# Eight gate blocks and six z blocks of the last piece stand inside its two state-space chunks

## The chip, the cores and the metric

One core of one Trainium2 chip runs one program. The metric is the device time in microseconds of one execution; several executions are timed and their median is given. One further execution is taken with the hardware profiler, and all rows of the profile below are of that one.

## What is computed

One inference step of a decoder layer for 512 prompt tokens and 8 sequences of 4 sampled tokens. Two branches run on the normed input, an RG-LRU and a Mamba-2 state-space (SSD) branch; they are merged by sigmoid gates, and a mixer of 16384 experts (PEER) follows. Of the reference this matters here:

```python
h = rmsnorm(x, norm_mix)
rg_x, rg_gate, ssd_z, ssd_xbc, ssd_dt, merge = split(h @ w_in)
...
acum = cumsum(dts * A, axis=2)                       # per chunk of 128 tokens
decay = exp(where(mask, acum_i - acum_j, -inf))
wgt = einsum(Cs, Bs) * decay * dts
y_intra = einsum(wgt, xs)
S = einsum(exp(last - acum) * dts * xs, Bs)
h_next = exp(last) * h + S
y_inter = einsum(Cs, h) * exp(acum)
y = y_intra + y_inter + ssd_d * xs
y = y * silu(ssd_z)
y_b = rmsnorm(y, ssd_norm) @ w_ssd_out
g_a, g_b = split(merge)
x = x + (sigmoid(g_a) * y_a + sigmoid(g_b) * y_b) @ w_out
x = x + peer(rmsnorm(x, norm_ffn), ...)              # 128 gathered rows of u and of v a token
```

## The kernel before

The tokens are cut into three pieces (class Piece): chunk 0; chunk 1 with the 32 sampled tokens; chunks 2 and 3, 256 columns wide. A piece goes through its dense work in one order: the xBC blocks with their convolution, the SSD chunks, the gate blocks of g_b (`gb`), the 16 z blocks, then the output projections and the expert queries. A block is one 128 x 1024 slice of a weight matrix (512 KB) times the piece's columns, eight matmuls. The slices come in a fixed order through a ring of four (`wring`), refilled by DMAs that SP issues.

The expert part of the tokens runs beside the dense work of the next piece. It is cut into groups of 32 tokens and each group into 32 slots. In a slot GpSimd gathers a row of u and a row of v for each partition (rings of 4 and 8 places), VectorE takes a dot product (`dot`, line 1759), and every fourth slot TensorE adds a quad of v rows (`values`, line 803). At certain slots VectorE works out the indices of the next group (`route_keys`, `route_pairs`, `route_rows`), TensorE sums a group's values in one bank of PSUM (`total`, bank F_BANK) and VectorE adds them to the tokens (`flush`, line 1810). A table of due slots (`due_slots`, from the weights in `dense_steps`) says for each dense step up to which slot the slots are issued behind it; all engines follow the same table, each in its own program order. From group 9 on only expert work is left (the wide part, from about 1640 us), and it runs at the pace of the gathers.

An SSD chunk (`ssd_chunk`) has a head and four steps g = 0 to 3, eight heads each, handled as two halves. In a step:
- TensorE makes the decay rows of a half (`acum_rows`, line 562), the intra product of a half (`intra`, line 615), the pair sums of the next step (`decay_sums`, line 545), the state product (line 662) and the next step's inter product (`inter`, line 601).
- ScalarE makes the decays of a half (`decays`: four Relu on the rows in PSUM, line 1025, and one exponential, line 1031), and in `scaled_by_head` multiplies x by its head factor (line 1013) and, after `inter`, the state (line 1018); then it takes the exponential of the pair sums (`eas`, line 1052).
- VectorE makes the weights of a half (line 1529) from the decays, y from both products (lines 1567, 1572, 1581) and the new state (line 1584).

`acum_rows` waits until the Relu before it has read its bank. In chunk 0 two gate blocks already stand in each step, in the totals' bank (`gate_b`, line 506), and VectorE does the scaling there; with the sampled tokens of piece 1 one gate block stands at each sequence. In piece 2 the eight gate blocks (ScalarE: Tanh, line 1273) and the sixteen z blocks (ScalarE: Silu, line 1284; VectorE: lines 1900 and 1902) come one after another behind chunk 3 in two alternating banks (`unit`, line 493), each z block followed by a matmul that adds up the squares (line 513).

## Time and profile before

| | |
|---|---|
| median of 3 runs | 2299.59 us (2299.22 to 2300.23) |
| the profiled execution, its span | 2320.7 us |
| mean granted TensorE clock | 0.838 of full speed |
| busy: TensorE, VectorE, GpSimd, ScalarE | 73%, 66%, 40%, 26% of the span |
| DMA, mean over the span | 344 GB/s |
| chunk 2, first matmul | 1020.4 us |
| chunk 3, first matmul | 1072.4 us |
| first gate block of piece 2 | 1127.9 us |
| z block 6 of piece 2 | 1190.4 us |
| wide part | from about 1640 us |

The profiled execution is given by its span, from the first to the last instruction; it is 21 us longer than the median of the runs. The last five rows are places on the span, which the sections below refer to.

### The profile page before, as it was taken

What the parts mean: (1) busy time and instruction counts of PE and PEld (TensorE: products, weight loads), DVE (VectorE), ACT (ScalarE), POOL (GpSimd) and SP (SyncE); (2) the same over time, 40 slices, a digit from 0 to 9 for tenths busy, and PEclk for the clock granted to TensorE, in tenths of its full rate; (3) what the DMA queues carried; (4) which work ended last, traced back from release to release, by engine and by line L of the source; (5) the groups of instructions that cost most, each with busy time, mean ns of one, the idle gap of its engine ahead of it and who ended that gap; (6) DMA issues with size and microseconds to landing.
All of it is one profiled execution on the core that took longest, in us unless ns stands there. A gap on an engine that the chain in (4) does not pass through costs nothing.

```text
span 2320.7 us, 30868 instructions
## 1 busy us (share of the span) xinstructions
PE 1685.3 (73%) x10511; PEld 1161.4 (50%) x10511; DVE 1524.1 (66%) x4016; ACT 593.3 (26%) x1758; POOL 929.9 (40%) x840
## 2 busy tenths in 40 slices
PE   7899977686798889887999889996534433443444
PEld 7799977532686776665677667663100000000000
DVE  4534168877578536876656776535379778877865
ACT  4436155400145123445323341111011000010001
POOL 0000001155534553544454455566544544454442
PEclk9999999768899999998999999998656566666566
DMA  6487768399999999986899899998999999999996
GB/s 242 127 263 253 254 198 282 93 342 406 399 397 389 394 409 347 328 336 216 318 387 351 338 391 379 399 379 310 402 422 422 421 421 421 419 410 412 414 411 265
DMA packets 181932, 798.73 MB, mean 344 GB/s; under 512 B 20976, under 2 KB 21232, under 8 KB 147856
## 3 DMA queue, kind: packets, MB, share of 16 engines
q0 software_dynamic: 119808, 570.48, 62.6%
q1 hardware_dynamic: 59616, 219.33, 26.0%
q10 hardware_dynamic: 2352, 6.95, 1.0%
q8 instruction: 85, 1.39, 0.2%
q14 instruction: 71, 0.58, 0.1%
HBM read 779.81 MB, written 12.14 MB: 341 GB/s over the span
## 4 chain that ended last, share of the span: by engine, by line
PE 21%; DMA 15%; DVE 9%; issue 5%; POOL 3%; ACT 1%; another core or an unknown queue 1%; POOLq 0%; DVEq 0%; ACTq 0%
PE ps L493 10%; DMA s_wr<-in_uv,s_gidx 5%; PE ps L820 4%; DMA s_exr<-in_uv,s_gidx 3%; PE ps L803 2%; DMA s_scr<-in_uv,s_gidx 2%; PE ps L476 2%; DMA s_hT<-in_uv,s_gidx 2%; DVE s_exr L1759 1%; DMA s_xr<-in_uv,s_gidx 1%; DMA s_exr<-in_v,s_gidxT 1%; DVE s_wr L1759 1%; DMA s_hnr<-in_uv,s_gidx 1%; PE ps L562 1%
## 5 line engine op out<-in xcount | busy, mean ns | idle before, releaser
L493 PE MATMUL ps<-s_hnr,s_wr 128*128 128x256 f32 (+2 forms) x3968 | 677.8, 329 | 50.2 <-ACT s_hist_p L985 25.4
L493 PEld LDWEIGHTS ps<-s_hnr,s_wr 128*128 128x128 f32 x3968 | 606.4, 196 | 130.3 <-issue 79.8
L1361 POOL DMA_INDIRECT s_exr<-in_u,s_gidx x288 | 315.1, 1094 | 805.9 <-DVE s_act_z L1759 419.8
L1759 DVE CUSTOM_DVE_ANT_0 s_exr<-s_exr,s_tbg 128x1024 f32<-128x1024 f32 x407 | 491.1, 1221 | 182.9 <-DMA s_exr<-in_u,s_gidx 117.1
L1373 POOL DMA_INDIRECT s_exr<-in_v,s_gidxT x256 | 276.3, 1079 | 201.1 <-issue 80.5
L820 PE MATMUL ps<-s_exr,s_sw 128*32 128x512 f32 x476 | 158.0, 1050 | 168.9 <-DVE s_sw L1788 168.9
L1406 POOL DMA_INDIRECT s_exr<-in_uv,s_gidx x119 | 141.6, 1190 | 150.5 <-PE ps L820 122.0
L803 PE MATMUL ps<-s_exr,s_zb 128*32 128x512 f32 x1072 | 153.1, 659 | 34.7 <-DMA s_exr<-in_v,s_gidxT 24.8
L1181 ACT ACTIVATE s_gth<-s_g 128x4 f32<-128x4 f32 x64 | 13.2, 206 | 617.7 <-DVE s_g L1777 617.7
L1454 DVE SCALAR_TENSOR_TENSOR s_scr<-s_scr,s_par 128x128 f32<-128x128 f32 (+2 forms) x288 | 122.0, 426 | 48.5 <-ACT s_scr L991 40.6
L820 PEld LDWEIGHTS ps<-s_exr,s_sw 128*32 128x32 f32 x476 | 25.2, 159 | 249.0 <-DVE s_sw L1788 196.1
L820 PE MATMUL ps<-s_scr,s_sw 128*32 128x512 f32 x160 | 89.1, 1044 | 62.7 <-DVE s_sw L1788 62.7
L820 PE MATMUL ps<-s_wr,s_sw 128*32 128x512 f32 x152 | 86.1, 1053 | 59.1 <-DVE s_sw L1788 59.1
L476 PE MATMUL ps<-s_xr,s_wr 128*128 128x128 f32 (+2 forms) x768 | 124.7, 320 | 0.7 <-DMA s_wr<-in_wstream 0.4
L476 PEld LDWEIGHTS ps<-s_xr,s_wr 128*128 128x128 f32 x768 | 112.5, 191 | 19.0 <-issue 10.2
L493 PE MATMUL ps<-s_xr,s_wr 128*128 128x128 f32 (+2 forms) x640 | 99.0, 309 | 3.4 <-DMA s_wr<-in_wstream 1.8
L493 PEld LDWEIGHTS ps<-s_xr,s_wr 128*128 128x128 f32 x640 | 90.1, 193 | 12.7 <-issue 6.8
L820 PE MATMUL ps<-s_xr,s_sw 128*32 128x512 f32 x80 | 71.2, 1045 | 31.0 <-DVE s_sw L1788 23.4
L820 PE MATMUL ps<-s_hT,s_sw 128*32 128x512 f32 x80 | 71.1, 1044 | 30.4 <-DVE s_sw L1788 30.4
L820 PE MATMUL ps<-s_hnr,s_sw 128*32 128x512 f32 x76 | 68.1, 1052 | 31.4 <-DVE s_sw L1788 31.4
L803 PEld LDWEIGHTS ps<-s_exr,s_zb 128*32 128x32 f32 x1072 | 32.7, 116 | 114.0 <-issue 110.9
L1759 DVE CUSTOM_DVE_ANT_0 s_scr<-s_scr,s_tbg 128x1024 f32<-128x1024 f32 x40 | 48.7, 1224 | 52.8 <-DMA s_scr<-in_uv,s_gidx 52.4
(321 smaller groups left out, 2678.3 us busy)
## 6 DMA issues: line engine op xcount, KB each, us to landing
s_wr<-in_wstream SPq DMA_DIRECT2D x360, 512.0 KB
s_tbg<-s_h2e ACTq DMA_DIRECT2D x36, 128.0 KB
s_exr<-in_u,s_gidx POOLq DMA_INDIRECT x288
s_exr<-in_v,s_gidxT POOLq DMA_INDIRECT x268
s_xr<-in_sample_h_in SPq DMA_DIRECT2D x8, 512.0 KB
s_scr<-in_sample_h_in SPq DMA_DIRECT2D x8, 512.0 KB
out_sample_h_out<-s_xr SPq DMA_DIRECT2D x8, 512.0 KB
out_sample_h_out<-s_scr SPq DMA_DIRECT2D x8, 512.0 KB
```

The costliest lines, as they stand in the source:

```text
L476: last = pe.matmul(ps[:, 4, 0:pc.n], wring[:, slot, k, :], rhs[:, k, :], start=kk == 0 and k == 0, stop=kk == 1 and k == KT - 1)
L493: last = pe.matmul(ps[:, o % 2, 0:n], wring[:, slot, k, :], rhs[:, k, :], start=k == 0, stop=k == KT - 1)
L562: last = pe.matmul(ps[:, 0, k * CH:(k + 1) * CH], dac[:, h:h + 1].to_broadcast([P, P]), tri, start=True, stop=True)
L803: last = pe.matmul(ps[GT * c:GT * (c + 1), V_BANK + h, :], ZB[:, i % 2, 31 * t + 31:31 * t + 63], v[:, 512 * h:512 * (h + 1)], start=quad ...
L820: last = pe.matmul(ps[GT * c:GT * (c + 1), bank + h, :], sw[:, q % 2, GT * c:GT * (c + 1)], v, start=quad == 0, stop=quad == SLOTS // 4 - 1)
L1181: act.activation(gth[:, cols], g3[:, cols], ACT.Tanh, scale=GELU_S).then_inc(quad_th, 1)
L1361: pool.indirect_dma_start(uring[n % URING], None, a["u"], bass.IndirectOffsetOnAxis(ap=gidx[:, i % 2, s:s + 1], axis=0)).then_inc(u_in[n % ...
L1373: pool.indirect_dma_start(vring[n % VRING], None, a["v"], bass.IndirectOffsetOnAxis(ap=gidxT[:, i % 3, t:t + 1], axis=0)).then_inc(v_in[n ...
L1406: pool.indirect_dma_start(xring[k], None, a["uv"], bass.IndirectOffsetOnAxis(ap=gidx[:, i % 2, s:s + 1], axis=0)).then_inc(x_in[k], 16)
L1454: ins = dve.scalar_tensor_tensor(out=acc, in0=row[:, k:k + pc.convn], scalar=pcol(weights, blk, k), in1=acc, op0=ALU.mult, op1=ALU.add)
L1759: dve.tensor_tensor_reduce(out=u, in0=u, in1=tbg[:, i % 2, :], scale=1.0, scalar=0.0, op0=ALU.mult, op1=ALU.add, accum_out=act_z[:, i % 2, ...
```

## The change

Only the last piece's order changes in its work. Chunk 2 takes one gate block in each of its four steps. Chunk 3 takes the other four gate blocks in step 0 (two inside, two behind it) and z blocks 0 to 5 in steps 1 to 3, two a step. All of them go through the totals' bank (`beside`), which holds one block at a time: a block waits until ScalarE has read the one before (`beside_kept`) and until VectorE has flushed the last total. Z blocks 6 to 15 follow behind chunk 3 as before. An early z block is gated with Tanh in place of Silu, so ScalarE reads it twice (Tanh and a copy), VectorE makes the product in two operations, ScalarE squares it, VectorE adds the squares up and multiplies by the norm's gain. The buffers for it are those of the final norm's gain (`nf`, loaded later) and of the dt weights. The fills get due slots of their own; flushes are placed ahead of the next fill (`flush_slots`); the first tile's final norm comes one group later (`NORM_SLOT`). On ScalarE the decays of the second half are moved from the start of a step to the end of the step before, ahead of the slots, in chunks 1 to 3.

```diff
...
+        self.fill = {c: [[] for _ in range(NG)] for c in chunks}
+        if len(chunks) == 2:
+            self.fill[chunks[0]] = [[("gb", g)] for g in range(NG)]
+            self.fill[chunks[1]] = [[("gb", NG + k) for k in range(4)]] + \
+                [[("z", 2 * g + k) for k in range(2)] for g in range(NG - 1)]
+        elif not samples:
+            self.fill[chunks[0]] = [[("gb", 2 * g), ("gb", 2 * g + 1)] for g in range(NG)]
...
-        out += [(("ssd", c, 0), 9.0)] + [(("ssd", c, g + 1), 7.0 + gates) for g in range(NG)]
+        out += [(("ssd", c, 0), 9.0)]
+        for g in range(NG):
+            fills = [(("fill", c, g, k), unit) for k in range(len(pc.fill[c][g]))]
+            out += fills[0:2] + [(("ssd", c, g + 1), 7.0)] + fills[2:]
...
+            def beside(pc, u):
+
+                slot = (pc.u0 + u) % RINGW
+                pe.wait_ge(w_full[slot], 16 * ((pc.u0 + u) // RINGW + 1))
+                pe.wait_ge(beside_kept, issued["beside"])
                 pe.wait_ge(flushed, issued["totals"])
                 for k in range(KT):
                     last = pe.matmul(ps[:, F_BANK, 0:pc.n], wring[:, slot, k, :], pc.HN[:, k, :],
                                      start=k == 0, stop=k == KT - 1)
                 last.then_inc(unit_done, 1)
+                issued["beside"] += 1
...
                     if g + 1 < NG:
                         acum_rows(2 * g + 2)
-                    if gates:
-                        gate_b(pc, 2 * g)
+                    filler(g, 0)
                     intra(2 * g)
                     if g + 1 < NG:
                         acum_rows(2 * g + 3)
-                    if gates:
-                        gate_b(pc, 2 * g + 1)
+                    filler(g, 1)
                     intra(2 * g + 1)
...
                     pace.after(pc, "ssd", c, g + 1)
+                    filler(g, 2)
+                    filler(g, 3)
...
+            def early_z(pc, n):
+
+                done(pc, U_Z + n)
+                if n >= 2:
+                    act.wait_ge(y_gated, XB * pc.p + n - 1)
+                act.activation(z_th[n % 2][:, 0:pc.n], ps[:, F_BANK, 0:pc.n], ACT.Tanh, scale=0.5)
+                act.activation(z_in[n % 2][:, 0:pc.n], ps[:, F_BANK, 0:pc.n], ACT.Copy).then_inc(beside_kept, 1)
+                if n:
+                    early_square(pc, n - 1)
+
+            def early_square(pc, n):
+                act.wait_ge(yg_ready, XB * pc.p + n + 1)
+                act.activation(z_in[n % 2][:, 0:pc.n], pc.XBC[:, n, :], ACT.Square).then_inc(yg_sq, 1)
...
                 for g in range(NG):
-                    decays(2 * g + 1)
-                    if gates:
-                        if g >= 2:
-                            act.wait_ge(inter_mm, c * NG + 2 * g - 3)
-                        gate_b(pc, 2 * g)
-                    if not gates:
+                    if g == 0:
+                        decays(1)
+                    filler(g, 0)
+                    if not first:
                         scaled_by_head(g)
                     act.wait_ge(pair_mm, c * NG + (g + 1))
                     act.wait_ge(inter_read, c * NG + g)
                     act.activation(eas, ps[:, 4, :], ACT.Exp).then_inc(eas_ready, 1)
                     if g + 1 < NG:
                         decays(2 * g + 2)
-                    if gates:
-                        if g >= 2:
-                            act.wait_ge(inter_mm, c * NG + 2 * g - 2)
-                        gate_b(pc, 2 * g + 1)
+                    filler(g, 1)
+                    if g + 1 < NG:
+                        decays(2 * g + 3)
                     pace.after(pc, "ssd", c, g + 1)
+                    filler(g, 2)
+                    filler(g, 3)
...
+            def early_product(pc, n):
+
+                j = n % 2
+                th, zin = z_th[j][:, 0:pc.n], z_in[j][:, 0:pc.n]
+                dve.wait_ge(beside_kept, KT * len(PIECES) + n + 1)
+                dve.wait_ge(y_done, NG * (pc.c_end - 1) + n // 4 + 1)
+                ch.link(dve.scalar_tensor_tensor(out=th, in0=th, scalar=1.0, in1=zin, op0=ALU.add, op1=ALU.mult))
+                dve.scalar_tensor_tensor(out=pc.XBC[:, n, :], in0=th, scalar=0.5, in1=pc.XBC[:, n, :],
+                                         op0=ALU.mult, op1=ALU.mult).then_inc(yg_ready, 1)
+
+            def early_norm(pc, n):
+
+                zin, total = z_in[n % 2][:, 0:pc.n], z_sum[:, 0:pc.n]
+                dve.wait_ge(yg_sq, XB * pc.p + n + 1)
+                if n:
+                    ch.step(dve.tensor_tensor(total, zin, total, ALU.add))
+                else:
+                    ch.step(dve.tensor_copy(total, zin))
+                ch.wait()
+                dve.tensor_scalar(pc.XBC[:, n, :], pc.XBC[:, n, :], pcol("ssd_norm", n), None, ALU.mult).then_inc(y_gated, 1)
...
                     if g + 1 < NG:
                         weights(2 * g + 2)
+                    filler(g, 0)
+                    filler(g, 1)
...
-                if 2 <= i <= WIDE + 1 and s in ((14, 26) if i < WIDE else (8, 12)):
-                    flush(i - 2, int(s in (12, 26)))
+                if (i, s) in FLUSH:
+                    flush(i - 2, FLUSH[i, s])
...
-                for b in range(0 if pc.early_gates else KT):
-                    pace.after(pc, "gb", b)
                 dve.wait_ge(y_done, NG * pc.c_end)
-                for n in range(XB):
+                for n in range(pc.ze, XB):
...
```

The rows of the order below are instructions in program order; a name left of the arrow is what is written, in brackets stand the semaphores that it waits for. First ScalarE, step 1 of chunk 2, before: the head factors, the state, the exponential of the pair sums, then both decays of the next step.

```order
L1013 ACTIVATE s_xr<-s_xr,s_par 128x128 x4
L1018 ACTIVATE s_hT<-s_hT,s_cdec 128x64 [waits ed_ready,inter_mm]
L1018 ACTIVATE s_hT<-s_hT,s_cdec 128x64 x7
L1052 ACTIVATE s_scr<-ps 128x512 [waits inter_read,pair_mm]
L1025 ACTIVATE s_scr<-ps,s_ac 128x128 [waits dec_ready,ab_mm]
L1025 ACTIVATE s_scr<-ps,s_ac 128x128 x3
L1031 ACTIVATE s_scr<-s_scr 128x512 [waits wgt_ready,seg_ready]
L1025 ACTIVATE s_scr<-ps,s_ac 128x128 [waits dec_ready,ab_mm]
L1025 ACTIVATE s_scr<-ps,s_ac 128x128 x3
L1031 ACTIVATE s_scr<-s_scr 128x512 [waits wgt_ready,seg_ready]
```

And the same step now (the lines are those of the changed kernel):

```order
L1053 ACTIVATE s_sce<-ps 128x256 [waits unit_done]
L1089 ACTIVATE s_xr<-s_xr,s_par 128x128 x4
L1094 ACTIVATE s_hT<-s_hT,s_cdec 128x64 [waits ed_ready,inter_mm]
L1094 ACTIVATE s_hT<-s_hT,s_cdec 128x64 x7
L1126 ACTIVATE s_scr<-ps 128x512 [waits inter_read,pair_mm]
L1101 ACTIVATE s_scr<-ps,s_ac 128x128 [waits dec_ready,ab_mm]
L1101 ACTIVATE s_scr<-ps,s_ac 128x128 x3
L1107 ACTIVATE s_scr<-s_scr 128x512 [waits wgt_ready,seg_ready]
L1101 ACTIVATE s_scr<-ps,s_ac 128x128 [waits dec_ready,ab_mm]
L1101 ACTIVATE s_scr<-ps,s_ac 128x128 x3
L1107 ACTIVATE s_scr<-s_scr 128x512 [waits wgt_ready,seg_ready]
```

The first row is new, the Tanh that waits for the gate block (`unit_done`); it stands ahead of the head factors, and so of all that follows in the step.

TensorE, step 1 of chunk 2, before: decay rows, intra product, decay rows, intra product, pair sums.

```order
L562 MATMUL ps<-s_con,s_DA 128x128 [waits seg_ready]
L562 MATMUL ps<-s_con,s_DA 128x128 x3
L615 MATMUL ps<-s_scr 64x128 [waits intra_read,wgt_ready]
L615 MATMUL ps<-s_scr 64x128 x3
L562 MATMUL ps<-s_con,s_DA 128x128 [waits seg_ready]
L562 MATMUL ps<-s_con,s_DA 128x128 x3
L615 MATMUL ps<-s_scr 64x128 [waits wgt_ready]
L615 MATMUL ps<-s_scr 64x128 x3
L545 MATMUL ps<-s_con,s_DA 64x128 [waits eas_ready]
```

And now, with the gate block (`s_hnr,s_wr`) behind the first decay rows:

```order
L611 MATMUL ps<-s_con,s_DA 128x128 [waits seg_ready]
L611 MATMUL ps<-s_con,s_DA 128x128 x3
L543 MATMUL ps<-s_hnr,s_wr 128x256 [waits flushed,beside_kept,w_full1]
L543 MATMUL ps<-s_hnr,s_wr 128x256 x7
L664 MATMUL ps<-s_scr 64x128 [waits intra_read,wgt_ready]
L664 MATMUL ps<-s_scr 64x128 x3
L611 MATMUL ps<-s_con,s_DA 128x128 [waits seg_ready]
L611 MATMUL ps<-s_con,s_DA 128x128 x3
L664 MATMUL ps<-s_scr 64x128 [waits wgt_ready]
L664 MATMUL ps<-s_scr 64x128 x3
L588 MATMUL ps<-s_con,s_DA 64x128 [waits eas_ready]
```

The block stands ahead of both intra products, and the second decay rows keep their wait for the Relu (`seg_ready`).

VectorE at the end of the head of chunk 2, before: dot products of the slots, then the first weights.

```order
L1759 ISA s_exr,s_act_z<-s_exr,s_tbg 128x1024 [waits u_in2]
L1759 ISA s_act_z 128x1
L1759 ISA s_exr,s_act_z<-s_exr,s_tbg 128x1024 [waits u_in3]
L1759 ISA s_act_z 128x1
L1529 TENSOR_TENSOR s_scr<-s_scr 128x512 [waits intra_mm,dec_ready,cb_sb]
L1529 TENSOR_TENSOR s_scr<-s_scr 128x512 [waits intra_mm,dec_ready]
```

And now:

```order
L1868 ISA s_exr,s_act_z<-s_exr,s_tbg 128x1024 [waits u_in2]
L1868 ISA s_act_z 128x1
L1919 TENSOR_TENSOR s_x2e<-ps,s_x2e 32x512 [waits fin_mm]
L1868 ISA s_exr,s_act_z<-s_exr,s_tbg 128x1024 [waits u_in3]
L1868 ISA s_act_z 128x1
L1632 TENSOR_TENSOR s_scr<-s_scr 128x512 [waits intra_mm,dec_ready,cb_sb]
L1632 TENSOR_TENSOR s_scr<-s_scr 128x512 [waits intra_mm,dec_ready]
```

The flush of the totals' bank (`s_x2e<-ps`) has moved here from behind step 1; the first gate block of chunk 2 waits for it (`flushed`).

## Rows read from the trace of the kernel before

**Rows 1.** Stretches: length, busy us of PE, PEld, DVE, ACT, POOL, clock, DMA, GB/s

```profile
1020.40:1072.40 52.00, 36.72 (x296) 27.40 (x297) 36.60 (x65) 30.51 (x96) 19.42 (x19) 0.87 0.62 215
1072.40:1127.90 55.50, 41.90 (x314) 29.81 (x315) 41.42 (x89) 30.81 (x99) 24.48 (x24) 0.84 0.71 226
1127.90:1190.40 62.50, 62.48 (x299) 47.64 (x299) 36.04 (x92) 11.14 (x24) 32.30 (x31) 0.95 1.01 393
...
1233.40:1640.00 406.60, 354.89 (x1973) 252.85 (x1972) 241.12 (x603) 92.06 (x213) 224.20 (x207) 0.95 0.96 364
```

**Rows 2.** Waits of TensorE, 1020 to 1128 us: us in total, times, longest

```profile
PE ps L562 <- ACT s_scr L1025: 11.2, 6, 3.4
PE ps L615 <- DVE s_scr L1529: 8.0, 2, 6.6
PE ps L562 <- issue: 5.3, 2, 4.3
```

**Rows 3.** Timeline of TensorE in the two chunks: start, us, instructions, idle before, releaser

```profile
1051.30 1.16 PE L562 MATMUL ps<-s_con,s_DA 128*128 128x128 f32 x8 [0.65 <-ACT s_scr L1025]
...
1055.70 1.06 PE L562 MATMUL ps<-s_con,s_DA 128*128 128x128 f32 x8
...
1060.74 1.16 PE L562 MATMUL ps<-s_con,s_DA 128*128 128x128 f32 x8 [3.39 <-ACT s_scr L1025]
...
1066.87 1.92 PE L803 MATMUL ps<-s_exr,s_zb 128*32 128x512 f32 x16
...
1072.40 0.38 PE L628 MATMUL ps<-s_DA,s_con 128*128 128x32 f32 x2 [1.53 <-DVE s_hT L1584]
...
1080.06 2.08 PE L562 MATMUL ps<-s_con,s_DA 128*128 128x128 f32 x8 [4.32 <-issue]
```

**Rows 4.** Timeline of ScalarE in the two chunks and at the first gate block

```profile
1054.20 1.26 ACT L1013 ACTIVATE s_xr<-s_xr,s_par 128x128 f32<-128x128 f32 x4
...
1057.18 2.02 ACT L1018 ACTIVATE s_hT<-s_hT,s_cdec 128x64 f32<-128x64 f32 x8 [1.71 <-PE ps L601]
1059.10 0.57 ACT L1052 ACTIVATE s_scr<-ps 128x512 f32<-128x512 f32 x1
...
1068.90 0.58 ACT L1052 ACTIVATE s_scr<-ps 128x512 f32<-128x512 f32 x1
...
1089.60 1.02 ACT L1172 ACTIVATE s_evac<-ps 128x1024 f32<-128x1024 f32 x1 [4.07 <-PE ps L803]
...
1134.66 0.38 ACT L1273 ACTIVATE s_xr<-ps 128x256 f32<-128x256 f32 x1 [10.72 <-PE ps L493]
```

**Rows 5.** Timeline of TensorE: gate blocks 0 and 1, and 2 to 5

```profile
1127.92 10.16 PE L493 MATMUL ps<-s_hnr,s_wr 128*128 128x256 f32 x32 [2.59 <-issue]
...
1139.87 14.08 PE L493 MATMUL ps<-s_hnr,s_wr 128*128 128x256 f32 x64
```

**Rows 6.** Timeline of TensorE in chunk 0, half a step

```profile
90.67 1.95 PE L506 MATMUL ps<-s_hnr,s_wr 128*128 128x128 f32 x16
...
94.51 1.16 PE L562 MATMUL ps<-s_con,s_DA 128*128 128x128 f32 x8 [1.30 <-ACT s_scr L1025]
```

**Rows 7.** Timeline of VectorE in the two chunks

```profile
1037.28 1.22 DVE L1759 CUSTOM_DVE_ANT_0 s_exr<-s_exr,s_tbg 128x1024 f32<-128x1024 f32 x1
...
1057.81 0.69 DVE L1810 TENSOR_TENSOR s_x2e<-ps,s_x2e 32x512 f32<-32x512 f32 x1
...
1093.48 1.29 DVE L1529 TENSOR_TENSOR s_scr<-s_scr 128x512 f32<-128x512 f32 x2
...
1114.65 0.18 DVE L1717 CAST s_tk_if<-s_tk_i 128x32 f32<-128x32 uint32 x1
...
1118.05 1.21 DVE L1759 CUSTOM_DVE_ANT_0 s_exr<-s_exr,s_tbg 128x1024 f32<-128x1024 f32 x1
```

**Rows 8.** VectorE's groups by line and shape, 1165 to 1240 us: busy us, mean ns

```profile
L1900 DVE TENSOR_TENSOR s_scr<-s_scr,s_xr 128x256 f32<-128x256 f32 x16 | 6.8, 425 | 28.8 <-ACT s_scr L1284 28.8
```

**Rows 9.** Waits of GpSimd, 1090 to 1128 us

```profile
POOL s_exr L1361 <- DVE s_act_z L1759: 12.7, 3, 6.9
```

More of the change, by code:

```diff
@@ L140, with flush_slots @@
 DUE = due_slots()
+NORM_SLOT = {i + (3 if GROUPS[i][0] == 0 else 2): tile for i, tile in LAST_OF.items() if i < WIDE}
+assert DUE[(len(PIECES) - 1, "z", XB - 1)] < SLOTS * min(NORM_SLOT) + 28
 assert all(DUE[(p, "wq", 9)] <= SLOTS * EDGE[p - 1] + EDGE_SLOT for p in (1, 2))
+def flush_slots():
+    order = [(pc.p,) + name for pc in PIECES for name, _ in dense_steps(pc)]
+    before_fill = {DUE[order[k - 1]] for k, name in enumerate(order) if name[1] == "fill" and name[0]}
+    out = {}
+    for i in range(2, WIDE):
+        for h, s in enumerate((6, 18)):
+            total = i * SLOTS + s
+            late = max(d for d in range(9) if not any(total < at <= total + d for at in before_fill))
+            out[i, s + late] = h
+    return out
+FLUSH = flush_slots()
 class Pace:
@@ L430, in _ @@
                     sp.dma_start(a["prompt_h"], hT).then_inc(h_stored, 16)
-                for u in range(pc.u0 + (U_Z if pc.early_gates else U_GB) + RINGW, pc.u0 + U_GA + RINGW):
+                for u in range(pc.u0 + U_Z + pc.ze + RINGW, pc.u0 + U_SR + RINGW):
+                    refill(u)
+                if last:
+                    sp.wait_ge(y_gated, XB * p + pc.ze)
+                    sp.dma_start(nf, a["nf"]).then_inc(ld_s, 16)
+                for u in range(pc.u0 + U_SR + RINGW, pc.u0 + U_GA + RINGW):
                     refill(u)
@@ L508, in gate_b, with stats @@
                 last.then_inc(unit_done, 1)
-                issued["gates"] = KT * pc.p + b + 1
-            def stats(pc, src, k, n):
-                last = pe.matmul(ps[:, 2, 0:pc.n], ones, src, start=k == 0, stop=k == n - 1)
+                issued["beside"] += 1
+            def gate_b(pc, b):
+                beside(pc, U_GB + b)
+            def early_z(pc, n):
+                beside(pc, U_Z + n)
+            def stats(pc, src, k, n, k0=0):
+                last = pe.matmul(ps[:, 2, 0:pc.n], ones, src, start=k == k0, stop=k == n - 1)
                 if k == n - 1:
@@ L550, in ssd_chunk, with filler @@
             def ssd_chunk(pc, c, col):
-                dac, first, gates = DA[:, c, :], c == 0, pc.early_gates and not pc.samples
+                dac, first, fill = DA[:, c, :], c == 0, pc.fill[c]
+                def filler(g, k):
+                    if k < len(fill[g]):
+                        kind, i = fill[g][k]
+                        (gate_b if kind == "gb" else early_z)(pc, i)
+                        pace.after(pc, "fill", c, g, k)
                 def tokens(k):
@@ L842, in total @@
                     pe.wait_ge(flushed, 2 * i)
-                pe.wait_ge(gb_kept, issued["gates"])
+                pe.wait_ge(beside_kept, issued["beside"])
                 issued["totals"] = 2 * i + h + 1
@@ L1270, in _ @@
                     samples(pc)
-                for b in range(0 if pc.early_gates else KT):
-                    done(pc, U_GB + b)
-                    act.activation(pc.M[:, b, :], out(pc, O_GB + b), ACT.Tanh, scale=0.5).then_inc(out_free[(O_GB + b) % 2], 1)
-                    pace.after(pc, "gb", b)
                 act.wait_ge(y_done, NG * pc.c_end)
@@ L1575, in ssd_chunk @@
                     dve.wait_ge(intra_read, c * NG + (g + 1))
-                    if gates:
+                    if first:
                         skip_added(g)
@@ L1585, in ssd_chunk @@
                     pace.after(pc, "ssd", c, g + 1)
+                    filler(g, 2)
+                    filler(g, 3)
+                if pc.ze and c == pc.chunks[-1]:
+                    early_norm(pc, pc.ze - 1)
             def samples(pc):
```

118 lines of the change are left out of this document (72 added, 46 removed).

## The prediction

> **What bounds the kernel now.** I first cut the span into stretches at the first matmul of chunk 2, of chunk 3, of the first gate block, and of z block 6 [rows 1]. In the two chunks TensorE is busy 36.7 of 52.0 us and 41.9 of 55.5 us, its mean granted clock is 0.87 and 0.84 of full speed, and the DMA engines move only 215 and 226 GB/s. From 1127.9 us on, where the eight gate blocks and the first z blocks run, TensorE is busy 62.5 of 62.5 us and the DMA engines are full at 393 GB/s. So the chunks have idle TensorE time and idle DMA, and the blocks behind them pay full price. The question is whether the blocks fit into the idle time or lengthen the chain that causes it.
>
> The list of TensorE's waits in the two chunks says what that chain is [rows 2]: six waits, 11.2 us, at line 562 (the decay rows) for line 1025 on ScalarE (the Relu), and two, 8.0 us, for VectorE's first weights. One step of a chunk, seen on TensorE [rows 3] and on ScalarE [rows 4], reads as follows. ScalarE multiplies x by its head factors (1054.20), waits for TensorE's inter product, multiplies the state (1057.18), takes the exponential (1059.10), then the Relu; only then does TensorE's next group of decay rows start (1060.74, after 3.39 us of waiting). A step of a chunk is a loop through ScalarE, not a list of matmuls.
>
> **The change, part by part.** The point to compare is the first matmul of z block 6: before it, both kernels do the two chunks, eight gates and z blocks 0 to 5, and 1190.4 us - 1020.4 us = 170.0 us is what this takes now [rows 1].
>
> *Price of one block.* Four gate blocks take 14.08 us [rows 5], 3.5 us each at the upper clock level. A quad of expert values, which the slots put between, costs 1.9 us [rows 3].
>
> *Where ScalarE takes the block's result.* In the new program the Tanh of a step's first block stands ahead of the head factors, the state, the exponential and the Relu, and ScalarE works in order. So after the block ends, TensorE waits for Tanh 0.4 us, head factors 1.2 us [rows 4], and the 3.56 us from the state's first multiplication to TensorE's restart (1057.18 to 1060.74) [rows 3, 4]: together 5.2 us. Before, the head factors ran ahead of the inter product, and the first decay rows and the first intra product ran beside ScalarE. Chunk 0, which already has two blocks a step, shows the same wait without the scaling (there VectorE does it): the block at 90.67 us, then the decay rows at 94.51 us after 1.30 us of idleness [rows 6]. With the scaling of x and state put in (1.2 + 2.0), that is 4.5 us, as much as my 5.2 us less the intra product beside it.
>
> *A step with one block.* Decay rows 1.0 us (a row of 1.06 us whose end overlaps the next), block 3.5, the wait 5.2, and from the second decay rows to the next step's first ones 4.4 us (1051.30 to 1055.70) [rows 3]: 14.1 us, and 1.9 us for a quad that stands at the step's end.
>
> *Chunk 2, four gates.* The first block waits until VectorE has emptied the totals' bank. That flush (0.69 us) now stands ahead of the dot product that began at 1037.28 us [rows 7], so the block starts at 1038.0 us. Step 0 ends at 1038.0 + 3.5 + 5.2 + 4.4 = 1051.1 us, step 1 at + 14.1 + 1.9 = 1067.1 us, step 2 at 1083.1 us. The last step has no decay rows: block 3.5, Tanh 0.4, an emptying of the values' banks that is queued there 1.0 (the row at 1089.60 [rows 4]), factors and state 3.2, from the exponential to the next chunk's first matmul 3.5 (1068.90 to 1072.40) [rows 3, 4], one dot product 1.2: 12.8 us. Chunk 3 starts at 1095.9 us, not 1072.4.
>
> *Chunk 3, four gates and six z, counted from its start.* VectorE's first weights began 21.1 us after the start (1093.48) [rows 7]. The slots there now hold a route block more (1114.65 to 1118.05, 3.4 us) and the flush (0.7), less the dot product behind the flush (1.2) and some small work: the first block starts at 23.0. Step 0 has two blocks inside and two behind: 3.5 + 5.2 + 1.0 + 3.5 + 1.9 (quad) + 3.4 + 3.5 + 0.5 (the bank passes from Tanh to the next block) + 3.5 + 1.9 = 27.9, to 50.9. Step 1, z 0 and 1: a z block is read twice (Tanh and copy), so its wait is 5.6: 1.0 + 3.5 + 5.6 + 1.0 + 3.5 + 3.4 + 1.9 = 19.9, to 70.8. After step 2 the next z block needs another flush, and VectorE gets there late. The exponential ends at 79.9; then the next weights to 82.3, two gated products with norms (four 256-wide operations of 0.43 us a block [rows 8], 3.4 us), a route block 3.4, three dot products 3.6, four 512-wide operations 2.8 and the flush 0.7: 96.2. Step 3: block 3.5, Tanh, copy and square 1.2, factors and state 3.2, exponential 0.6, to 104.7; then VectorE's first product 0.7, two norms and products 3.4, a route block 3.4, two dot products 2.4, three operations 2.1: z block 6 starts at 116.7. VectorE's new work is on the path only in these last two steps.
>
> So z block 6 starts at 1095.9 + 116.7 = 1212.6 us instead of 1190.4: **22 us later**, with all added matmuls at the upper level.
>
> *The clock.* They won't all be. After idle time this kernel's matmuls run at the lower level (1.2 of 2.4 GHz) for some microseconds: the decay rows take 2.08 us at 1080.06, after 4.32 us of waiting, and 1.16 us at 1051.30 [rows 3]; the first two gate blocks took 10.16 us, where two take 7.04 [rows 5], 3.1 us for one such episode. I count nine pauses of about 4 us or more that the new order makes (three steps and the first block in each chunk, the end of chunk 3), and charge 2 us each, between nothing and 3.1, because part of the slow work lies beside ScalarE: **+18 us**, bounds 0 and 28.
>
> *The single bank.* Tanh on 256 columns takes 0.38 us [rows 4], and only between the two gates behind step 0 of chunk 3 does nothing else stand; elsewhere the bank is read before TensorE reaches the next block, so I charge 0.5 us once. The Trainium skill (Perfetto Trace Analysis, section Matmuls) asks that independent matmul groups rotate through different PSUM banks, so that emptying one overlaps the next. By that rule all fourteen blocks in one bank would pay, an estimated 14 x 0.4 = 6 us on top; the order of the program puts other matmuls between them.
>
> *At nothing.* The second Relu of a step moved ahead of the slots; the weights' refills moved ahead of the chunk's end on SP's queue (the DMA engines have room there, 0.62 and 0.71 busy [rows 1]); the late load of the final gain; the first tile's final norm one group later; ScalarE's table loads saved among the z blocks (TensorE never waits there); a few statistics matmuls fewer. Each lies beside the busy TensorE of the later stretch or in the chunks' waits; uncovered, each is worth 0.3 to 3 us, of both signs.
>
> *Is the delay given back?* Not by the gathers: GpSimd waited 12.7 us of the chunks' last 38 us for VectorE to free a place [rows 9], so the rings are full at the chunks' end now as well, and the stretch from 1233 to 1640 us keeps the DMA engines at 0.96 [rows 1] with nothing more to run ahead with. **Sum: 22 + 18 = 40 us.** It is made against the profiled execution, 2320.7 us; the runs' median, 2299.6 us, is 0.9% below it, and I put the same 40 us on the median: 2339.6 us.
>
> **Rivals.**
> - *The blocks fill the idle time.* If ScalarE were not held up, the three largest waits of the chunks (11.2 + 8.0 + 5.3 = 24.5 us [rows 2]) would be covered: 2299.6 - 24.5 = 2275 us, faster. For it: idle TensorE, idle DMA, and chunk 0, whose steps with two blocks show one wait of 1.30 us [rows 6]. Against it: ScalarE's order. It decides from the point where the Relu no longer stands behind the block's Tanh and the scaling.
> - *The chain as I say, but TensorE stays at the upper level*, since the blocks are work that it lacked: + 22, 2322 us. For it: the pause of 1.30 us in chunk 0 leaves the decay rows at 1.16 us [rows 6]. Against it: the new pauses are of 4 to 5 us, and 4.32 us was followed by 2.08 us. The Trainium skill (TensorE: Matmul & The Clock Gate, section What's actually happening) says that the throttled state is the default and that activity releases it, and the gate blocks from 1139.87 us on agree, at 3.5 us each.
> - *Given back later*: the DMA engines set the time behind 1190 us whatever the start; 2300 us. Against it: TensorE is busy 62.5 of 62.5 us there [rows 1], and the full rings.
>
> **How the numbers follow.** Forecast, 28 to 52 us slower: 0.58. Upper clock, 12 to 28 us: 0.19. Slower still, by a wait overlooked: 0.04. Given back: 0.05. Filled: 0.14. About 0.2% (4.6 us) is what a measurement of this kernel can tell from no change; so faster 0.14, same 0.05, slower 0.81. The range from 2306 to 2357 us leaves out the fill, the delay given back and most of the overlooked wait; the forecast's own is 2328 to 2352 us.
>
> **What would show it.** In the changed trace: chunk 3's first matmul 20 to 30 us later than at 1072.4; in its steps a wait of 4 to 6 us at the second decay rows, released by the Relu; z block 6 near 1230 us; the granted clock in the chunks no higher than 0.87; from there on the same rows as before, shifted. The forecast is wrong if that wait stays under 2 us, or if the time from z block 6 to the end shrinks by more than 5 us.

## The result and the profile after

The changed kernel takes 2345.39 us (median of 5 runs, 2339.63 to 2356.29) where the kernel before takes 2299.59 us (median of 5, 2295.47 to 2300.53). The ratio is 1.0198 (95% interval 1.0171 to 1.0225): 45.8 us slower. The forecast was 2339.6 us, 40 us slower.

The profiled execution of the changed kernel has a span of 2337.8 us; it is the fastest of the five runs (2339.63 us). That of before, on which the prediction rests, was 21 us longer than its runs, so before was profiled once more (experiment 1): span 2296.6 us. The comparison below is with this second profile, so it splits a difference of 41.2 us, not one of 45.8. First the stretches of the changed kernel, with the columns of [rows 1], cut at the first matmul of chunk 2, of chunk 3, at z block 6, and at the matmuls that end the dense work (x8, 32x512):

```profile
1016.74:1099.29 82.55, 57.74 (x376) 43.62 (x377) 41.68 (x77) 32.79 (x102) 29.50 (x28) 0.84 0.65 228
1099.29:1218.00 118.71, 86.85 (x524) 63.12 (x525) 73.91 (x177) 36.57 (x121) 43.36 (x43) 0.89 0.68 231
1218.00:1612.64 394.64, 370.34 (x2067) 283.67 (x2067) 247.92 (x606) 98.24 (x228) 208.84 (x196) 0.98 0.99 381
1612.64:2337.80 725.16, 303.50 (x1356) 53.82 (x1352) 537.14 (x1499) 52.26 (x151) 338.68 (x296) 0.62 0.98 402
```

The same four stretches of the second profile of before:

```profile
1019.69:1065.78 46.09, 34.47 (x296) 25.92 (x297) 36.47 (x65) 30.52 (x96) 19.53 (x19) 0.93 0.70 242
1065.78:1175.70 109.92, 98.95 (x613) 73.35 (x613) 77.06 (x180) 41.84 (x123) 57.08 (x54) 0.95 0.92 337
1175.70:1570.09 394.39, 372.81 (x2072) 284.31 (x2068) 245.26 (x603) 100.01 (x230) 210.35 (x193) 0.97 0.98 375
1570.09:2296.60 726.51, 301.13 (x1356) 53.62 (x1352) 536.38 (x1499) 52.23 (x151) 339.06 (x296) 0.63 0.98 401
```

From chunk 2's first matmul to z block 6, the same blocks in another order, the kernel takes 201.3 us now and 156.0 us before: 45.3 us. Behind z block 6 there is 1.1 us less (394.6 and 394.4 us, 725.2 and 726.5 us), and chunk 2 begins 3.0 us earlier (1016.74 and 1019.69 us), which leaves the 41.2 us. That start lies between 1014.4 and 1023.3 us in the profiles of all the kernels below, and why it moves stays open. So the loss is made in the chunks, and almost nothing of it is given back behind them.

What it is made of, TensorE's waits between chunk 2's first matmul and z block 6 of the changed kernel, the view of [rows 2]:

```profile
PE ps L611 <- ACT s_scr L1101: 27.9, 8, 5.0
PE ps L543 <- DVE s_x2e L1919: 11.8, 3, 5.7
PE ps L530 <- DVE s_hT L1689: 7.9, 1, 7.9
PE ps L677 <- DVE s_hT L1689: 6.8, 1, 6.8
...
PE ps L898 <- ACT s_nf L1061: 0.8, 1, 0.8
PE ps L543 <- issue: 0.7, 2, 0.5
```

And of the second profile of before, from chunk 2's first matmul to the first gate block:

```profile
PE ps L562 <- ACT s_scr L1025: 8.9, 8, 2.2
PE ps L615 <- DVE s_scr L1529: 8.9, 2, 6.6
PE ps L493 <- issue: 2.6, 1, 2.6
PE ps L628 <- DVE s_hT L1584: 1.5, 1, 1.5
```

The decay rows (L611, before L562) waited 8.9 us for the Relu and now wait 27.9; the wait for VectorE's first weights has become one for the flush (8.9 and 11.8 us); the waits at the two chunks' ends for the last state have grown from 1.5 and 2.6 (this one without a named releaser) to 6.8 and 7.9 us. With the rows left out, the waits add up to 56.6 us now and 22.6 us before, 34.0 us more. The other 11.2 us are busy time of TensorE (144.6 and 133.4 us in the two stretches), at granted clocks of 0.84 and 0.89 where before has 0.93 and 0.95. One step of the changed chunk 2 on TensorE, the view of [rows 3]:

```profile
1049.93 1.06 PE L611 MATMUL ps<-s_con,s_DA 128*128 128x128 f32 x8
1050.83 3.62 PE L543 MATMUL ps<-s_hnr,s_wr 128*128 128x256 f32 x16
1054.38 0.66 PE L664 MATMUL ps<-s_scr 128*64 128x128 f32 x8
1059.48 2.08 PE L611 MATMUL ps<-s_con,s_DA 128*128 128x128 f32 x8 [4.45 <-ACT s_scr L1101]
...
1068.65 1.16 PE L611 MATMUL ps<-s_con,s_DA 128*128 128x128 f32 x8
```

and on ScalarE, the view of [rows 4]:

```profile
1054.48 0.38 ACT L1053 ACTIVATE s_sce<-ps 128x256 f32<-128x256 f32 x1 [7.55 <-PE ps L543]
1054.77 1.26 ACT L1089 ACTIVATE s_xr<-s_xr,s_par 128x128 f32<-128x128 f32 x4
1055.93 2.00 ACT L1094 ACTIVATE s_hT<-s_hT,s_cdec 128x64 f32<-128x64 f32 x8
1057.84 0.58 ACT L1126 ACTIVATE s_scr<-ps 128x512 f32<-128x512 f32 x1
1058.32 1.11 ACT L1101 ACTIVATE s_scr<-ps,s_ac 128x128 f32<-128x128 f32 x4
```

ScalarE stands idle for 7.55 us until the block ends, and only then takes the Tanh, the head factors, the state, the exponential and the Relu, while TensorE waits. The head factors, and the state from the inter product on, could have run in those 7.55 us. From the block's end to TensorE's restart it is 5.1 us (1054.38 to 1059.48), and the decay rows then take 2.08 us, at the lower of the two clock levels.

### The profile page after: what moved, and what is told of

It is laid out like the page before. It is cut to its first block, busy times and chain, and to the rows that moved or that the text cites. A ratio compares the mean times of both kernels' runs of the same rounds, so it can differ in the third digit from the quotient of the medians.

```text
span 2337.8 us, 30862 instructions
## 1 busy us (share of the span) xinstructions
PE 1695.6 (73%) x10501; PEld 1171.8 (50%) x10501; DVE 1528.5 (65%) x4028; ACT 588.4 (25%) x1760; POOL 922.1 (39%) x840
## 4 chain that ended last, share of the span: by engine, by line
PE 18%; DMA 15%; DVE 11%; issue 4%; POOL 3%; ACT 1%; POOLq 0%; DVEq 0%; ACTq 0%
PE ps L530 8%; DMA s_wr<-in_uv,s_gidx 5%; DMA s_exr<-in_uv,s_gidx 4%; PE ps L872 3%; DVE s_exr L1868 2%; PE ps L855 2%; PE ps L513 2%; PE ps L543 2%; DMA s_exr<-in_v,s_gidxT 2%; DMA s_xr<-in_uv,s_gidx 1%; DMA s_hnr<-in_uv,s_gidx 1%; DVE s_wr L1868 1%; POOL s_exr L1479 1%; DMA s_hT<-in_uv,s_gidx 1%; PE ps L898 1%
## 5 line engine op out<-in xcount | busy, mean ns | idle before, releaser
L530 PE MATMUL ps<-s_hnr,s_wr 128*128 128x128 f32 (+2 forms) x3744 | 627.3, 326 | 51.5 <-ACT s_hist_p L1034 24.2
L530 PEld LDWEIGHTS ps<-s_hnr,s_wr 128*128 128x128 f32 x3744 | 565.2, 197 | 123.0 <-issue 74.2
L513 PE MATMUL ps<-s_xr,s_wr 128*128 128x128 f32 (+2 forms) x768 | 124.7, 320 | 1.5 <-DMA s_wr<-in_wstream 1.2
L513 PEld LDWEIGHTS ps<-s_xr,s_wr 128*128 128x128 f32 x768 | 112.5, 191 | 19.2 <-issue 10.5
L543 PE MATMUL ps<-s_hnr,s_wr 128*128 128x256 f32 (+2 forms) x480 | 108.6, 392 | 12.6 <-DVE s_x2e L1919 11.8
L543 PEld LDWEIGHTS ps<-s_hnr,s_wr 128*128 128x128 f32 x480 | 93.3, 235 | 31.0 <-issue 23.7
L872 PE MATMUL ps<-s_xr,s_sw 128*32 128x512 f32 x80 | 71.0, 1043 | 31.8 <-DVE s_sw L1897 31.8
L530 PE MATMUL ps<-s_xr,s_wr 128*128 128x128 f32 (+2 forms) x576 | 84.3, 299 | 5.7 <-DVE s_xr L1796 3.7
```

Source lines behind the costliest of these rows:

```text
L513: last = pe.matmul(ps[:, 4, 0:pc.n], wring[:, slot, k, :], rhs[:, k, :], start=kk == 0 and k == 0, stop=kk == 1 and k == KT - 1)
L530: last = pe.matmul(ps[:, o % 2, 0:n], wring[:, slot, k, :], rhs[k], start=k == 0, stop=k == KT - 1)
L543: last = pe.matmul(ps[:, F_BANK, 0:pc.n], wring[:, slot, k, :], pc.HN[:, k, :], start=k == 0, stop=k == KT - 1)
L872: last = pe.matmul(ps[GT * c:GT * (c + 1), bank + h, :], sw[:, q % 2, GT * c:GT * (c + 1)], v, start=quad == 0, stop=quad == SLOTS // 4 - 1)
```

## The experiments

Ratios are to the kernel before, run beside it on the same chip, with 95% intervals; the experiments ran on different chips, so ratios are compared and not medians. The last two columns come from each one's profile: the length of chunk 2, and from its first matmul to z block 6, in us.

| | median, us | ratio | chunk 2 | to z 6 |
|---|---|---|---|---|
| before, second profile (1) | 2298.50 | 1.0005 (0.9990 to 1.0021) | 46.1 | 156.0 |
| the change | 2345.39 | 1.0198 (1.0171 to 1.0225) | 82.6 | 201.3 |
| 2 none inside | 2298.21 | 1.0006 (0.9992 to 1.0019) | 46.5 | 155.4 |
| 3 chunk 2's gates | 2317.16 | 1.0090 (1.0076 to 1.0104) | 82.0 | 177.9 |
| 7 gates only | 2329.36 | 1.0143 (1.0125 to 1.0162) | 81.9 | 186.3 |
| 4 late reading | 2300.07 | 1.0013 (1.0002 to 1.0024) | 59.6 | 157.4 |
| 8 late reading, gates only | 2301.21 | 1.0026 (1.0011 to 1.0042) | 59.9 | 158.6 |
| 5 late reading, early flush | 2285.55 | 0.9964 (0.9948 to 0.9980) | 52.4 | 142.2 |
| 9 early flush | 2334.86 | 1.0158 (1.0131 to 1.0185) | 73.1 | 187.1 |
| 6 block first | 2336.16 | 1.0182 (1.0157 to 1.0207) | 76.2 | 192.3 |
| 10 pauses filled | 2331.63 | 1.0159 (1.0132 to 1.0186) | 73.2 | 189.4 |

**1. Before once more** (no edit).

> The kernel before, unchanged, profiled once more, because its first profile (span 2320.7 us) was 21 us longer than its timed runs while the changed kernel's profile (2337.8 us) was not, so that the two profiles differ by 17.1 us and the runs by 45.8 us. If the first profile of before was an ordinary one: the same landmarks within 2 us (chunk 2 to z block 6 170 us, z block 6 to the end 1130 us). If it carried a one-off loss: a span near 2297 us, and the 21 us are missing in one stretch, which this profile then names; I expect the stretch behind z block 6, since the changed kernel's is 10 us shorter there. The time itself: 2299.6 us within 0.2%.

The time is the same, and the span is 2296.6 us, so the first profile carried a loss of its own, 24 us. But I looked for it in the wrong place: the two chunks took 94.9 us in place of 107.5, from chunk 2 to z block 6 it is 156.0 us in place of 170.0, and z block 6 to the end is 1120.9 us in place of 1130.3. So 14 of the 24 us lay where the prediction took its base. VectorE's timeline of the first profile, at the heads of chunks 2 and 3, shows two waits that belong to it:

```profile
1025.37 1.29 DVE L1538 TENSOR_TENSOR s_scr<-ps,s_DT 128x512 f32<-128x512 f32 x2 [3.75 <-remote]
...
1081.02 1.29 DVE L1538 TENSOR_TENSOR s_scr<-ps,s_DT 128x512 f32<-128x512 f32 x2 [5.37 <-remote]
```

The same two in the second profile:

```profile
1022.66 1.29 DVE L1538 TENSOR_TENSOR s_scr<-ps,s_DT 128x512 f32<-128x512 f32 x2 [1.74 <-PE ps L575]
...
1068.94 1.28 DVE L1538 TENSOR_TENSOR s_scr<-ps,s_DT 128x512 f32<-128x512 f32 x2
```

In the first one VectorE waits 3.75 and 5.37 us for something that no event of the profile names ("remote"), in the second 1.74 us and nothing. ScalarE stood too ahead of its Relu there, 3.34 us ("remote") and 2.87 us ("issue"), where the second profile has 0.95 us behind TensorE and nothing. The 4.32 us at line 562 in [rows 3], which nothing explained either ("issue"), is 1.33 us in the second profile, behind ScalarE. What held that one execution stays open.

**2. None inside** (pc.ge is the number of gates that stand inside).

```diff
-            self.fill[chunks[0]] = [[("gb", g)] for g in range(NG)]
-            self.fill[chunks[1]] = [[("gb", NG + k) for k in range(4)]] + \
-                [[("z", 2 * g + k) for k in range(2)] for g in range(NG - 1)]
+            self.fill[chunks[0]] = [[] for _ in range(NG)]
+            self.fill[chunks[1]] = [[] for _ in range(NG)]
...
+                for b in range(pc.ge, KT):
+                    unit(pc, U_GB + b, O_GB + b - pc.ge, pc.HNb)
+                    pace.after(pc, "gb", b)
```

> The changed kernel's program with its lists of inside blocks empty for the last piece: the eight gates and sixteen z blocks stand behind chunk 3 in two banks as before, but the other edits stay (second Relu of a step ahead of the slots, late gain, later final norm, gate results in other buffers, flush places by the new rule). My theory costs these edits at nothing: 2299.6 us within 6 us, and waits at the second decay rows as before (0.6 to 3.4 us). The rival, that the loss lies in these edits: 2310 us or more.

1.0006, and the path to z block 6 is 155.4 us: the edits that I costed at nothing show no cost. The loss comes with the blocks that stand inside.

**3 and 7. Chunk 2's gates, then all gates.** The lists are those of the change in chunk 2 for both, and in chunk 3 they are empty (3), or hold the four gates of step 0 (7); the rest stands behind as in experiment 2.

> Only chunk 2's four gate blocks stand inside; the other four gates and all sixteen z blocks are behind chunk 3 in two banks. My theory: chunk 2 takes 82 us where it took 52 (as in the changed kernel's profile), four blocks of 3.5 us fewer stand behind: 30 - 14 = 16 us slower, 2316 us (2308 to 2324), with 4.5 us waits at the second decay rows of chunk 2 and none of them in chunk 3. Rival, only z blocks cost (two reads, VectorE's products): 2300 us. Rival, the blocks fill idle time and the loss is in chunk 3: 2290 us or less.

> The changed kernel without the z blocks inside: the eight gates stand as in the change, all sixteen z blocks come behind chunk 3 in two banks. My theory: steps 1 to 3 of chunk 3 then take as long as before, about 22 us from the first decay rows of step 1 to z block 0, and z blocks 0 to 5 cost 35 us behind it, where the changed kernel takes 67 us from the same rows to z block 6: 9 us back, 2336 us (2330 to 2341); of the loss of 45 us some 20 are chunk 2's gates, 15 step 0 of chunk 3, 9 the z blocks. Rival, the z blocks' extra reads and VectorE work are most of the loss: 2320 us or less.

With the change itself these split the loss: 0.90% for chunk 2's four gates, 0.53% more for the four gates in step 0 of chunk 3, 0.55% more for the six z blocks, about 21, 12 and 13 us. Experiment 3 came where the theory put it, with the 82.0 us in chunk 2. In experiment 7 the z blocks' share was a little larger than the 9 us expected. Its median lies just under the range given (2330 us), its rival (2320 us or less) is farther off.

**4. The late reading.** On ScalarE, in every chunk but the first:

```diff
                 for g in range(NG):
                     if g == 0:
                         decays(1)
-                    filler(g, 0)
+                    if first:
+                        filler(g, 0)
                     if not first:
                         scaled_by_head(g)
...
                     if g + 1 < NG:
                         decays(2 * g + 2)
+                    if not first:
+                        filler(g, 0)
                     filler(g, 1)
```

> The changed kernel with one thing moved: on ScalarE the reading of a step's first inside block stands behind the head factors, the state, the exponential and the first Relu of the step, not ahead of them; TensorE's and VectorE's order are untouched. My theory (the block's result is taken ahead of the chain that the second decay rows need): those waits (2.7, 4.5, 4.5 in chunk 2; 4.5, 4.7, 5.0 in chunk 3) fall under 1 us, and those at the chunks' ends (6.8 and 7.9) to about 2: 36 us back, 2309 us (2300 to 2320). Rival, a block costs what it costs because TensorE works through it and one bank holds it: 2345 us within 6. Rival, once ScalarE is not held up the blocks fill the idle time as the change's arithmetic would have it: 2275 to 2293 us, faster than before.

One place in ScalarE's order takes back 1.85 of the 1.98%. TensorE's waits from chunk 2's first matmul to z block 6:

```profile
PE ps L543 <- DVE s_x2e L1922: 13.1, 3, 5.7
PE ps L611 <- ACT s_scr L1101: 3.9, 2, 3.5
PE ps L530 <- DVE s_hT L1692: 3.7, 1, 3.7
PE ps L677 <- DVE s_hT L1692: 2.3, 1, 2.3
```

and the step of chunk 2 that was shown above, on TensorE and then the Relu and the Tanh on ScalarE:

```profile
1043.12 1.06 PE L611 MATMUL ps<-s_con,s_DA 128*128 128x128 f32 x8
1044.01 3.62 PE L543 MATMUL ps<-s_hnr,s_wr 128*128 128x256 f32 x16
...
1048.15 1.16 PE L611 MATMUL ps<-s_con,s_DA 128*128 128x128 f32 x8
...
1054.50 1.16 PE L611 MATMUL ps<-s_con,s_DA 128*128 128x128 f32 x8
```

```profile
1045.73 1.10 ACT L1101 ACTIVATE s_scr<-ps,s_ac 128x128 f32<-128x128 f32 x4
...
1047.67 0.38 ACT L1053 ACTIVATE s_sce<-ps 128x256 f32<-128x256 f32 x1 [0.18 <-PE ps L543]
```

The 4.45 us are gone (the 3.9 us left at line 611 stand in the chunks' heads), since ScalarE's chain now runs beside the block (its Relu begins at 1045.73, and the block ends at about 1047.6), and the step takes 11.4 us in place of 18.7. The waits fell by 31.8 us (56.6 to 24.8) and not by the 36 us that I expected, but the path to z block 6 fell by 43.8 us, because the same 900 matmuls of the two stretches (376 + 524) now take 132.4 us (50.82 + 81.60) in place of 144.6 (57.74 + 86.85), at a granted clock of 0.94 and 0.95. So the time lies at the lower edge of the range given. The rival that ends under 2293 us fell: the kernel is no faster than before. What remains are the 13.1 us for the flush, in the place of the wait for VectorE's weights.

**5. Late reading and early flush.** The flushes that a block waits for are moved ahead on VectorE:

```diff
+            if late < 8:
+                late = 2 if i == 4 else 0
...
+                if (i, s) in FLUSH:
+                    flush(i - 2, FLUSH[i, s])
                 if i + 1 < NGR:
                     for j, at in enumerate(EDGE_ROUTE if i in EDGE else ROUTE):
...
-                if (i, s) in FLUSH:
-                    flush(i - 2, FLUSH[i, s])
```

> The kernel with the late ScalarE reading, and the three flushes that blocks wait for moved ahead on VectorE: one in front of chunk 2's head, one in front of a route block in chunk 3's head, one in front of the norms of step 2. In the run with the late reading TensorE waited 5.7 + 4.4 + 3.1 = 13.1 us for them. Theory 1, these waits are the rest of the loss and TensorE sets the time behind: they vanish, z block 6 comes some 13 us earlier and the kernel takes 2287 us (2283 to 2293), faster than before. Theory 2, the stretch behind z block 6 belongs to the gathers: with the late reading it was 400.7 us long where before's was 394.4, with 20.8 us of waits for v rows where before had 15.3, so an earlier z block 6 is given back there: 2296 to 2302 us, with 25 to 33 us of waits for v rows.

0.9964: by 0.36% faster than before, with an interval clear of 1, and theory 1. The profiled execution is the fastest of the eight (2280.06 us), so its rows show more gain than the median. The stretches, with the columns of [rows 1]:

```profile
1014.38:1066.80 52.42, 48.02 (x376) 36.02 (x377) 41.23 (x77) 32.90 (x102) 32.91 (x28) 1.00 0.89 337
1066.80:1156.54 89.74, 80.38 (x524) 58.06 (x525) 73.90 (x177) 36.64 (x121) 45.12 (x43) 0.96 0.90 317
1156.54:1552.44 395.90, 373.08 (x2066) 284.26 (x2066) 248.16 (x607) 98.26 (x228) 209.67 (x196) 0.98 0.98 380
```

and the waits to z block 6:

```profile
PE ps L532 <- DVE s_hT L1694: 3.8, 1, 3.8
PE ps L666 <- DVE s_scr L1637: 2.8, 2, 1.5
PE ps L679 <- DVE s_hT L1694: 2.4, 1, 2.4
PE ps L545 <- DVE s_x2e L1924: 1.6, 1, 1.6
...
PE ps L613 <- ACT s_scr L1103: 0.9, 2, 0.6
```

Chunk 2 with four gate blocks takes 52.4 us, 6 us more than without any, at full clock. Behind z block 6 it is 395.9 us as before, so the earlier start is kept; the longer 400.7 us of experiment 4, on which theory 2 stood, did not come again.

**9. Early flush alone**, the second edit of experiment 5 without the first.

> The changed kernel with only the three flushes moved ahead on VectorE; ScalarE reads the blocks where the change put it. In the changed kernel TensorE waited 5.7 + 5.0 + 1.2 = 11.8 us for them. My theory: the first blocks of both chunks start up to 5.7 and 3.4 us earlier and the rest of the chain, which runs through ScalarE, follows at its old length: 8 to 10 us back, 1.0155 to 1.0165 times before (2331 to 2336 us), with the waits at the second decay rows still 4.5 to 5 us. Rival, the two waits share a cause and one hides behind the other, so that only both moves together count: within 3 us of the changed kernel, 1.0185 to 1.021 times before.

1.0158, where the theory put it, but the interval overlaps that of the change (1.0171 to 1.0225), so the time alone does not settle it. The rows do: the waits for the flush are 1.6 us in place of 11.8, with 2.8 us of new ones for VectorE's weights. The two moves add up within the noise: 0.40% and 1.85% alone, 2.34% together. The path to z block 6 is 14 us shorter in this profile, the stretch behind it 403.2 us where the other experiments have 394 to 401, so the profile alone would show more than the times do. The waits at the second decay rows stay, here step 1 of chunk 2:

```profile
1050.45 2.08 PE L613 MATMUL ps<-s_con,s_DA 128*128 128x128 f32 x8 [4.45 <-ACT s_scr L1103]
```

**6. The block first**, on TensorE:

```diff
+                    if not first:
+                        filler(g, 0)
                     if g + 1 < NG:
                         acum_rows(2 * g + 2)
-                    filler(g, 0)
+                    if first:
+                        filler(g, 0)
                     intra(2 * g)
```

> The changed kernel with one thing moved on TensorE: a step's first inside block stands ahead of the first decay rows, not behind them; ScalarE is untouched. My theory says that from the block's end to the second decay rows the time is fixed by ScalarE (Tanh, head factors, state, exponential, Relu: 5.1 us in the profile), so the decay rows that move behind the block lie beside that for nothing: the waits fall from 4.5 to about 3.5 us in steps 1 and 2 of both chunks, step 0 is as it was (there the block waits for the flush), 4 us in all: 2341 us (2336 to 2345). Rival, the order on TensorE does not matter or the clock falls further: 2345 us and more with the waits at 4.5.

The interval overlaps that of the change, so the time decides nothing. The rows of a step do:

```profile
1044.70 3.62 PE L543 MATMUL ps<-s_hnr,s_wr 128*128 128x256 f32 x16
1048.15 1.05 PE L611 MATMUL ps<-s_con,s_DA 128*128 128x128 f32 x8
...
1053.35 1.94 PE L611 MATMUL ps<-s_con,s_DA 128*128 128x128 f32 x8 [3.56 <-ACT s_scr L1104]
```

From the block's end (about 1048.2) to the restart it is 5.1 us again; the rows moved behind the block come out of the wait, 3.56 us in place of 4.45. The length is ScalarE's. In the profile the path is 9.0 us shorter, where I had expected 4: all waits together fell by 3.6 us, and the other 5.4 us are TensorE's busy time, at granted clocks of 0.89 and 0.90.

**8. Late reading, gates only**: the ScalarE order of experiment 4 with the lists of experiment 7.

> Gates only, and with the late reading on ScalarE: z blocks all behind. If inside z blocks gain once ScalarE is not held up (their six steps took 50 us with the late reading, where 22 us of steps and 35 us of z blocks behind would be 57), this is slower than the late reading with z blocks: 2304 us (2300 to 2308). If inside z blocks gain nothing or the gathers behind take it back: 2300 us within 3.

1.0026 against 1.0013 with the z blocks inside, the intervals overlap, and 158.6 us against 157.4. Whether the six z blocks inside gain anything is not settled; no cost of theirs shows once ScalarE is not held up.

**10. The pauses filled.**

```diff
+                def keep_busy(bank, count):
+                    for k in range(count if fill[0] else 0):
+                        pe.matmul(ps[:, bank, 0:pc.n], ident, pc.HN[:, k % KT, :], start=True, stop=True)
...
+                            keep_busy(1, 5 if g == 0 and c == pc.chunks[0] else 8)
                         acum_rows(2 * g + 3)
```

Left out are the calls ahead of a chunk's first block and at its end, and the waits that keep a product from writing over a bank still to be read.

> The changed kernel with throwaway products added on TensorE in the pauses (they go into a bank that is free there and nobody reads them): 10 ahead of each chunk's first block, 5 or 8 ahead of the second decay rows of a step, 14 at each chunk's end, 0.44 us each at the upper clock level, so that they end before what TensorE waits for. Nothing else moves. My theory, that the pauses cost twice (as waits, and through the lower clock behind them): TensorE's instructions behind the pauses run at the upper level (decay rows 1.16 us where the changed kernel has 2.08, first blocks 3.6 where it has 6.7 and 5.4), and 8 to 14 us come back: 1.0140 to 1.0165 times before (2327 to 2335 us). Rival, the slow rows lie beside ScalarE's chain and cost nothing: within 3 us of the changed kernel, 1.0185 to 1.021. Rival, more activity lowers the clock: slower than the changed kernel, with a granted clock under 0.84 and 0.89 in the two chunks.

1.0159, in the range of the theory, but the interval overlaps a little with that of the change (1.0171 to 1.0225), so the rows are to decide. The stretches:

```profile
1014.63:1087.84 73.21, 68.42 (x467) 52.79 (x467) 41.60 (x77) 32.77 (x102) 30.55 (x28) 1.00 0.73 259
1087.84:1203.98 116.14, 103.38 (x620) 76.77 (x621) 73.92 (x177) 36.53 (x121) 44.34 (x43) 0.96 0.69 236
```

and the step:

```profile
1043.27 1.06 PE L611 MATMUL ps<-s_con,s_DA 128*128 128x128 f32 x8
...
1048.30 3.72 PE L695 MATMUL ps<-s_hnr,s_con 128*128 128x256 f32 x16
1052.81 1.16 PE L611 MATMUL ps<-s_con,s_DA 128*128 128x128 f32 x8 [0.80 <-ACT s_scr L1115]
...
1059.16 1.16 PE L611 MATMUL ps<-s_con,s_DA 128*128 128x128 f32 x8
```

The throwaway products (L695) fill the pause, the decay rows behind it take 1.16 us and no longer 2.08, and the step is 15.9 us long and not 18.7. The granted clock in chunk 2 is 1.00 in place of 0.84. So on the way to z block 6 the pauses cost 11.9 us more (201.3 against 189.4) when TensorE stands still in them, close to the 11.2 us of busy time that the change had added. The Trainium skill (TensorE: Matmul & The Clock Gate, section What's actually happening) has the throttled state as the default, released by activity; here the trace agrees, 1.16 us behind filled pauses and 2.08 us behind empty ones.

## Why the prediction held, and which of its steps did not

- *ScalarE's order.* Right. I counted 5.2 us from the block's end to TensorE's restart; it is 5.1 us. Experiment 4 shows the cause by taking it away.
- *The sums at the upper clock level.* I had 16.0 us for a step with block and quad, 75.5 us for chunk 2 and 116.7 us from there to z block 6. Experiment 10, the change with its pauses filled and its clock at 1.00 and 0.96, has 15.9, 73.2 and 116.1 us: 192.2 forecast, 189.4 measured. The 2.8 us between them lie at the first blocks: 17.6 and 23.0 us after their chunk's start in my sum, 15.4 and 22.4 us in experiment 10. I took both places from chunk heads of the first profile, which carried waits of its own.
- *The clock.* Charged at 18 us, with bounds 0 and 28. Measured against experiment 10 it is 11.9 us on the path, 1.3 us for each of the nine pauses where I charged 2, and some 9 us in the times (1.0198 and 1.0159, whose intervals overlap).
- *The base: the step that failed.* "170.0 us is what this takes now" was that of one long execution; in the second profile it is 156.0 us. That made the delay 14 us too small. The new order's sum, 192 + 18 = 210 us, was 9 us too large against 201.3 (2.8 us at the first blocks, 6.1 us of the clock). The two errors mostly cancel, which is luck, and the 40 us of the forecast stand for 45.3. I had seen that the profile was 21 us longer than the runs and took it to be spread evenly.
- *Not given back, edits at nothing.* Right: 394.6 and 394.4 us behind z block 6, and experiment 2, within its interval. The single bank was charged 0.5 us. TensorE waited 0.7 us at the blocks, and the total behind them 0.8 us for a copy to leave the bank. The Trainium skill (Perfetto Trace Analysis, section Matmuls) asks for rotating banks; the 6 us that I estimated from that rule did not show here.
- *VectorE's work for the z blocks.* I had it on the path in the last two steps only, with z block 6 at 116.7 us from chunk 3's start; it is 118.7 us. The wait for the last state there is 7.9 us, 1.1 us more than in chunk 2, which has no z block, and the z blocks' share of the loss is 0.55%.
- *The tell-tales.* Chunk 3's first matmul stands at 1099.29, 26.9 us later, and the waits at the second decay rows are 4.5 to 5.0 us (2.7 in chunk 2's first step, where a quad of 1.92 us lies beside ScalarE's chain). Z block 6 stands at 1218.0 and not near 1230, the clock in chunk 3 is 0.89 and not under 0.87, and against the first profile the time from z block 6 to the end shrank by 10.5 us, which by my own words would have spoken against the forecast. The first and the last go back to the base (against the second profile that time shrank by 1.1 us), and the clock fell less than I had charged for it.
- *The rival of the filled idle time.* I said that it decides from where the Relu no longer stands behind the block's Tanh. That is half of it: with that alone the kernel is level with before, and the blocks fill idle time only when the flush is early too, 2285.6 us. My price for it, 2275 us, took all of the waits as coverable, and some 14 us of waits are left to z block 6.

## What to carry to other kernels

Work put into an idle engine is free only if the engine that takes its result has nothing behind that reading which the idle engine waits for. Put the reading behind that chain in program order, and look for what must be free before the new work starts (here a bank that a flush empties). A wait also costs through the clock, so take both from rows. If the profiled execution is longer than the runs, find the stretch that is longer before taking a base from it, or take a second profile.
